# Order of units inside a job: products and row tiles in the first half-pass, sample denominators and bias in the odd ones

## The diff under test

Two orders change, and no instruction is added or removed. In the first half-pass the product (or K, or T) of a job that has just one unit beside its row tile now comes in front of the tile, on every engine that walks the list. In the odd half-passes DVE works the denominators of the samples before the bias of job 15, where it did so after it.

```diff
-    FIRST = ["N16 cg3", "N17 xv3", "N18 cg0", "N19 xv0", "N20 bg0", "N21 K0", "N22 cg1", "N23 K1", "N24 xv1", "N25 K2", "N26 T0 bg1", "N27 K3",
-             "N28 cg2", "N29 T1 K4", "N30 xv2", "N31 K5", "bg2 K6", "T2 bg3 K7", "q0 q1", "T3 q2 q3"]
+    FIRST = ["cg3 N16", "xv3 N17", "cg0 N18", "xv0 N19", "bg0 N20", "K0 N21", "cg1 N22", "K1 N23", "xv1 N24", "K2 N25", "T0 bg1 N26", "K3 N27",
+             "cg2 N28", "T1 K4 N29", "xv2 N30", "K5 N31", "bg2 K6", "T2 bg3 K7", "q0 q1", "T3 q2 q3"]
...
             for s in range(n + 1):
+                if h % 2 and TAIL.get(s) == "den":
+                    tail(h // 2, "den")
                 if s < n:
                     bias(h, s)
                 if s >= k + 1 and (s - 1) % k == 0:
                     final(4 * h + (s - 1) // k - 1)
-                if h % 2 and TAIL.get(s) == "den":
-                    tail(h // 2, "den")
                 if s < n:
                     for u in units_at(h, s):
                         unit(h, u)
```

## The computation

```python
h = rmsnorm(x, g) * (1 + scale) + shift
z = h @ w_in
bg, cg, xv, ga, q, k, v, gb = split_cols(z, [W_A, W_A, W_A, W_A, W_B, W_B, W_B, W_B])
y_a = bg * (cb + sum(ext[:, j:j + L] * cw[j] for j in range(3)))      # ext: prev rows, then cg * xv
y_a = y_a * silu(ga)
# B: dilated attention, (window, dilation) = (128,1), (512,4), (2048,16)
s = einsum(q, k) * 0.125 - slope * dist        # masked
# each pattern softmaxed; the three merged by their softmax denominators
y_b = o * silu(gb)
out = concatenate([y_a, y_b]) @ w_out
x = x + gate * out
```

## Where the time went without the edit

| What | us |
| --- | --- |
| Time, median of 3 runs | 2737.78 (2734.84 to 3090.81) |
| Profiled execution, its own time | 2728.23 |
| Its span, slowest core (core 7) | 2726.7, others from 2701.7 |
| PE busy | 2480.6 (91%) |
| DVE, ACT, POOL busy | 1174.7 (43%), 1196.2 (44%), 782.7 (29%) |
| Chain that ended last | PE 73%, DVE 9%, issue 7%, ACT 4% |
| First half-pass, 127 to 236 us | PE busy 74.77 of 109.00, ACT 69.05, DVE 58.45, POOL 31.27; granted clock 0.84 |

### One profiled run, no edit

One profiled execution on the slowest core, in us unless ns is written; L12 is line 12 of the kernel. 1 busy time (PEld: TensorE's weight loads), 2 busy tenths in 40 slices (PEclk: granted clock), 3 DMA queues, 4 the chain that ended last, 5 costly groups with the idle time before them and its releaser, 6 DMA issues.

```text
span 2726.7 us, 58260 instructions; the slowest of 8 cores (2701.7 to 2726.7 us)
## 1 busy us (share of the span) xinstructions
PE 2480.6 (91%) x20298; PEld 1321.9 (48%) x20298; DVE 1174.7 (43%) x2186; ACT 1196.2 (44%) x2237; POOL 782.7 (29%) x873
## 2 busy tenths in 40 slices
PE   5768999999999999999989977998997899999898
PEld 1534555555555545555555433444443345555443
DVE  1354744554446446554464451223226432332333
ACT  1565454454554544545545532554122235544322
POOL 2123323332233232322422433332104211222133
PEclk8879999999999999999999988999998899999999
DMA  9643245244443452444322548563404130332423
GB/s 228 130 125 82 42 96 80 61 102 43 79 90 43 94 73 58 87 69 79 86 37 79 106 87 155 160 210 132 43 1 48 18 49 1 67 67 39 118 93 132
DMA packets 357340, 231.00 MB, mean 85 GB/s; under 512 B 190598, under 2 KB 329998, under 8 KB 355003
## 3 DMA queue, kind: packets, MB, share of 16 engines
q1 hardware_dynamic: 242628, 184.56, 23.2%
q0 software_dynamic: 114432, 42.71, 16.2%
HBM read 205.70 MB, written 64.46 MB: 99 GB/s over the span
## 4 chain that ended last, share of the span: by engine, by line
PE 73%; DVE 9%; issue 7%; ACT 4%; POOL 2%; DMA 2%; SPq 2%; DVEq 0%; PEld 0%; another core or an unknown queue 0%; ACTq 0%; PEldq 0%; POOLq 0%
PE pair L518 20%; PE pair L756 7%; PE pair L532 6%; PE pair L1794 4%; PE pair L2547 4%; PE pair L2193 4%; PE pair L1924 3%; DVE pair L977 3%; PE pair L629 3%; PE pair L603 3%; PE pair L566 2%; PE pair L2200 2%; PE pair L2186 2%; ACT pT L833 1%; PE pair L587 1%
## 5 line engine op out<-in xcount | busy, mean ns | idle before, releaser
L977 DVE SCALAR_TENSOR_TENSOR pair<-T,pair 128x512 f32<-128x512 bf16 x704 | 453.2, 691 | 391.4 <-PE pair L603 381.7
L833 ACT ACTIVATE pT<-pair 128x1024 bf16<-128x1024 f32 x352 | 360.6, 1025 | 553.9 <-DVE pair L977 546.1
L518 PE MATMUL pair<-hT,w 128*128 128x512 bf16 x2048 | 495.4, 387 | 40.9 <-ACT U L821 16.9
L518 PEld LDWEIGHTS pair<-hT,w 128*128 128x128 bf16 x2048 | 184.8, 99 | 257.6 <-issue 68.0
L532 PE MATMUL pair<-w,hT 128*128 128x256 bf16 x2048 | 255.1, 280 | 15.8 <-ACT hT L779 11.3
L756 PE MATMUL pair<-hT,yt 128*128 128x512 bf16 x1024 | 225.9, 381 | 10.0 <-DMA yt<-Ysc 9.6
L518 PE MATMUL pair<-hT,wg 128*128 128x512 bf16 x1024 | 227.8, 379 | 0.0
L532 PEld LDWEIGHTS pair<-w,hT 128*128 128x128 bf16 x2048 | 196.7, 100 | 55.1 <-issue 21.4
L629 PE MATMUL pair<-pT,V 128*64 128x64 bf16 (+3 forms) x3328 | 144.1, 215 | 31.2 <-ACT pT L833 21.3
L756 PEld LDWEIGHTS pair<-hT,yt 128*128 128x128 bf16 x1024 | 98.7, 97 | 131.0 <-issue 13.9
L518 PEld LDWEIGHTS pair<-hT,wg 128*128 128x128 bf16 x1024 | 97.1, 98 | 121.6 <-issue 10.5
(11 more groups left out here) (296 smaller groups left out, 3714.4 us busy)
## 6 DMA issues: line engine op xcount, KB each, us to landing
V<-VN SPq DMA_DIRECT2D x32, 512.0 KB, 5.5
yt<-Ysc SPq DMA_DIRECT2D x16, 1024.0 KB, 5.0
xbuf<-xp SPq DMA_DIRECT2D x32, 512.0 KB, 4.9
V<-xp SPq DMA_DIRECT2D x24, 512.0 KB, 6.9
w<-w_in_e POOLq DMA_DIRECT2D x48, 256.0 KB, 7.9
awq<-ada_w_o SPq DMA_DIRECT2D x24, 512.0 KB, 5.0
awp<-ada_w_e SPq DMA_DIRECT2D x4, 2048.0 KB, 11.7
VN<-V SPq DMA_DIRECT2D x16, 512.0 KB, 3.0
```

The lines of the kernel that those rows point to most:

```text
L518: i = e.matmul(p[:, :], lhsT=W[:, k, c0:c0 + 128], rhs=hT[:, k, t0:t0 + 512], start=k == 0, stop=k == 7)
L833: e.activation(out=l.pT[J % 3].rearrange("p h n -> p (h n)"), in_=pair[J % 2][:, :], func=AF.Exp).then_inc(*l.exp.up(J))
L977: i = e.scalar_tensor_tensor(out=v, in0=t, scalar=float(SLOPES[2 * g + hh] * DIL[kind[1]]), in1=v, op0=ALU.mult, op1=ALU.add)
```

## Timing with the edit

Run time went down by 0.83%.

The changed kernel takes 2713.19 us, median of 3 runs (2712.74 to 2714.91), where the kernel before took 2737.78 us (2734.84 to 3090.81). The ratio of the runs is 0.9917, with a 95% interval of 0.9888 to 0.9946: about 23 us faster, between 15 and 31. The highest time of before is of a disturbed run; the medians here and in the experiments count such runs and the ratios leave them out, so a ratio is not always the quotient of the two times beside it.

A forecast was written before the change was run, and what follows sets the result against it. PE was taken as the limit, so its removed idle time counts: 9 us in the first half-pass and 9 in the odd half-passes, 18 us off 2738, give 2720 us, range 2706 to 2738 with 8 chances in 10.

The forecast's parts named there:

- the 20 us of named waits: First half-pass: PE's waits for the row tiles' bank, 13.0 us, and one 6.9 us wait for U; 9 us less.
- The wait of up to 6.9 us for U: First half-pass: ACT reading the product's bank sooner should cut this single wait, though the load of x comes no sooner.
- The way to the other side: Convolution waits on POOL and DVE delay the next tile's normalisation, a later bias delays the weighing: slower, about 2745 us.

## Afterwards

### Why the prediction was right, and where a step of it was off

**The main cause.** The kernel became 23 us faster (ratio 0.9917, interval 0.9888 to 0.9946) because PE stands less for banks that another engine reads in a fixed order. Most of it at least is the new order of units in the first half-pass: with that alone the kernel took 2714.16 us against 2732.03 (ratio 0.9934), and the half-pass up to the next one's first bias fell from 138.0 to 122.9 us, 15 us. The denominators in front of the bias gave 9 us when they were the only edit, 2717.92 against 2732.03 us (ratio 0.9966). What they add beside the new order is not shown: the whole change took 2713.19 us, the new order alone 2714.16 at another time, and in the trace of the whole change the seven odd half-passes in which they act took 676.8 us together, as many as before.

**The denominators: forecast 9 us less, measured 9 by themselves, partly through the clock.** The forecast took PE's wait of 1.72 us in each of seven odd half-passes for the bank with the samples' sums, 12.0 us, and kept 9 of the 12. The wait fell to 2.5 us over the seven, and as the only edit this part gave 9 us, with an interval of 5 to 13. That the later bias costs little held too: its exponential came 1.1 us later, and jobs 16 to 18 took 9.4 us where they took 9.2.

The clock was not in the sum. In 21 of 56 odd half-passes of the trace before, the step from the bias of job 15 to the next was 6.3 to 6.5 us instead of 4.8; in all 21 the product behind the wait had a granted clock of 0.50 to 0.66, in the other 35 it had 1.00. With the denominators first it had 1.00 in all 56. Jobs 14 to 18 took 17.4 us before where the clock held, 19.1 where it fell, and 16.4 after. So the wait alone was worth 1.0 us and the mean gain is 1.63 us, 11 us over the seven: about 7 from the wait, less than the 9 of the forecast, and 4 from the clock. That the size came out right was partly luck.

**The first half-pass: right in direction, too small, and its reason incomplete.** The forecast said that PE, with the product in front, has 1.9 to 3.4 us of work under ACT's 2.90 us of moving the tile, and took half of the 20 us of named waits, 9 us. The traces show 15 us less on the mean of eight cores, 138.4 to 123.8.

- The idle time was about right: PE's fell from 33.4 to 26.0 us, 7.4 less. The term that was missing is the clock. The same matmuls took 105.0 us before and 97.9 after in this stretch, because the granted clock rose from 0.87 to 0.89 on the cores to 0.92 to 0.96: 7.1 us that the forecast didn't count. PE stands less and is granted the lower level less.
- The turns' waits for ACT's move of the tile fell from 13.5 to 4.5 us. The wait of up to 6.9 us for U (ACT's copy of a cg product out of its bank), of which the forecast hoped for half, gave little: it ends on a late load of x, as the forecast saw, and came back as a wait of the next turn for the normalised tile, up to 8.5 us where the load was latest. Those waits rose from 2.2 to 5.3 us, and PE's waits for ACT's copy to V, out of the bank of key and value rows, from 1.0 to 5.6 us.
- The reason given first was PE's order, and ACT's order only for the single U wait. With PE's order alone the kernel was slower (ratio 1.0035, 1.0019 to 1.0051; the stretch 146.0 us in the median): the next product then waited 4.5 us for a bank that ACT read behind the tile and the squares. With the order of ACT, DVE, POOL and the queue alone it gained nothing (ratio 1.0017, 1.0003 to 1.0032; 142.0 us). Only both together give 122.9.

The Trainium skill ("TensorE: Matmul & The Clock Gate", section "Architectural detail: the array is 16× 32×32, not 1× 128×128") says that ScalarE and VectorE work their queues strictly first in, first out. The trace agrees: with PE's order alone ACT took up a product that had been done for 4.4 us only when the tile (2.90 us) and the squares (1.35 us) ahead of it in its program were through.

The same page of the Trainium skill, in "What's actually happening", says that the gate passes either half of TensorE's clock pulses or all. The products agree: the same 16 matmuls took 1.91 us at a granted clock of 1.00 in the changed kernel, and 3.38 us at 0.56, mostly the lower of two levels, behind a wait of 4.47 us in the kernel with PE's order alone.

**The way to the other side came in part.** The forecast feared that waits in front of a tile hold up the next tile's normalisation, and make the kernel slower. The turns' waits for the normalised tile did rise, by 3.1 us, and products wait 2.6 us for the convolution where they did not before; both are inside the 123.8 us of the stretch. On the core with the longest of these turns' waits it was the late load of x; whether the convolution had a share in the others is not shown.

**What stays open.** Jobs 3 to 7 of the odd half-passes, in which freshly loaded rows of V and sample keys are first used, took 1.6 us more on average in the trace of the changed kernel (22.7 against 21.1 us), 0.5 and 0.6 us more with either part alone. One such job differs between cores by up to 9 us in the same kernel. Whether the change lengthens them, and by that takes back the gain of the denominators, is open: in this trace the loss is as large as the 1.6 us gained in jobs 14 to 18, and there is no second trace of the whole change to set beside it. Timed, the two parts alone give 0.9934 times 0.9966, or 0.990, and the whole gives 0.9917, inside the intervals; so would be a whole change worth no more than the new order's 0.9934.

### What to carry to other kernels

Where two banks are handed round between a product and a slow reader, order the producer and the readers together: the short read first on the engine that has both, and on PE the work whose bank comes free first. One of the two orders alone moved the wait to the other bank and cost up to 0.35%. A small chain that frees a bank PE waits for belongs in front of a long instruction whose result isn't needed yet; of the 1.4 us by which PE's wait became shorter, 1.0 us came through in spite of the later bias where the clock held. A wait of 1.7 us on PE cost the clock as well in 21 of 56 cases. When pricing idle time of PE, look at the granted clock of the stretch too: in the first half-pass it was worth 7.1 us beside 7.4 us of idle time.

### What the runs showed of the hardware that was not expected

A wait of PE of 1.7 us can cost as much again behind it. The windows of one core of the kernel before, in an odd half-pass, are the products for the samples, the stretch with the wait, and the product behind it (columns as above):

```profile
495.80:498.60 2.80, 2.80 (x50) 2.70 (x48) 1.22 (x3) 1.43 (x2) 0.01 (x1) 1.00 0.21 47
499.00:501.30 2.30, 0.40 (x8) 0.35 (x6) 1.94 (x7) 0.67 (x1) 0.00 (x0) 1.00 0.01 4
501.30:504.30 3.00, 2.97 (x7) 0.86 (x6) 1.07 (x3) 0.35 (x1) 0.00 (x0) 0.53 0.02 5
```

The clock is at its full level through the wait and at about half, 1.2 of 2.4 GHz, in the product behind it. This trace has only seven of the product's eight matmuls, so the wait reads 1.93 us; on cores with all eight it reads 1.71 or 1.72 us. Its length does not decide: 15 of the 21 products at a lower clock stood behind a wait of 1.71 or 1.72 us, and 27 products behind the same wait kept the full clock and took 1.89 us. With the waits of the changed kernel, 0.25 to 0.89 us, the lower clock did not occur once in 56. What decides between the two cases of the longer wait is not shown.
